# Gate parts ahead of the counts, expert lists inside the last shared product, two shared down sums behind the first turned rows

### What is the reference?

```python
def moe(x, w_router, router_bias, w_eg, w_eu, w_ed, w_sg, w_su, w_sd):
    xt = x.reshape(B * L, D)
    scores = jax.nn.sigmoid((xt @ w_router).astype(F32))
    sel = scores + router_bias.astype(F32)
    ...                                     # best 4 of 8 groups, then the best 8 experts in them
    wsel = wsel / (jnp.sum(wsel, axis=-1, keepdims=True) + 1e-20) * ROUTED_SCALE
    gates = jnp.sum(jax.nn.one_hot(eidx, N_EXPERTS, dtype=F32) * wsel[..., None], axis=1)

    def expert_step(acc, ew):
        wg, wu, wd, gcol = ew
        h = jax.nn.silu(xt @ wg) * (xt @ wu)
        return acc + gcol[:, None] * (h @ wd).astype(F32), None

    acc, _ = lax.scan(expert_step, jnp.zeros((T, D), F32), (w_eg, w_eu, w_ed, gates.T))
    shared = ((jax.nn.silu(xt @ w_sg) * (xt @ w_su)) @ w_sd).astype(F32)
    return (acc + shared).astype(x.dtype).reshape(B, L, D)
```

### What does the change do?

The five instructions that make `TAB` columns 0 to 2 move from behind `colmax` to ahead of `shared(0)` and the counts on VectorE; `colmax` moves behind the first two one-hots. TensorE stops `shared(3)` after four of eight steps, makes both lists, and does the other four. Two of the five sums, (1, 1) and (2, 0), move behind the turned rows of the first pair. VectorE's `shared(1)` keeps its place ahead of the lists' reductions.

```diff
         g.extend(((f"cum{l}",), (f"sh{l}", 3), (f"lists{l}", 0), (f"lists{l}", 1), (f"flag{l}",)))
-        g.extend((f"sum{l}", j, n) for j in range(2) for n in range(2))
-        g.append((f"sum{l}", 2, 0))
+        g.extend(((f"sum{l}", 0, 0), (f"sum{l}", 0, 1), (f"sum{l}", 1, 0)))
         g.extend((f"rows{l}", q) for q in range(2))
+        g.extend(((f"sum{l}", 1, 1), (f"sum{l}", 2, 0)))
         g.append((f"moe{l}",))
...
                 end(last, (f"cum{l}",))
-                shared(3)
+                sh3 = begin((f"sh{l}", 3))
+                for c in range(4):
+                    pe.matmul(sh3[:, 0:T], sg[:, 1, c, P:2 * P], XT[:, c, :], start=(c == 0), stop=False)
...
                 for k in range(2):
                     pe.wait_ge(sem("onehot", l), k + 1)
                     end(meta(k, k, begin((f"lists{l}", k))), (f"lists{l}", k))
+                for c in range(4, KC):
+                    last = pe.matmul(sh3[:, 0:T], sg[:, 1, c, P:2 * P], XT[:, c, :], start=False, stop=(c == KC - 1))
+                end(last, (f"sh{l}", 3))
...
-                for j, (o, r) in enumerate(CH):
-                    for n in range(2 if j < 2 else 1):
-                        ps = begin((f"sum{l}", j, n))
...
+                def open_sum(j, n):
+                    o, r = CH[j]
+                    ps = begin((f"sum{l}", j, n))
...
+                for j, n in ((0, 0), (0, 1), (1, 0)):
+                    open_sum(j, n)
                 pe.wait_ge(sem("flag_ready"), l + 1)
                 go = pe.value_load(flagi[0:1, 0:1], min_val=0, max_val=1)
                 pe.wait_ge(sem("gathered", 0), 8 * PAIRS * l + 16)
                 for q in range(2):
                     end(turn_rows(0, q, begin((f"rows{l}", q))), (f"rows{l}", q))
+                for j, n in ((1, 1), (2, 0)):
+                    open_sum(j, n)
...
+            st.run(dve.tensor_copy(TAB[:, :, :, 0], MR))
+            st.after
+            st.run(TT(MR, MR, TAB[:, :, :, 0], ALU.subtract))
+            st.after
+            st.run(dve.tensor_copy(TAB[:, :, :, 1], MR))
+            st.after
+            st.run(TT(MR, MR, TAB[:, :, :, 1], ALU.subtract))
+            st.after
+            st.run(dve.tensor_copy(TAB[:, :, :, 2], MR))
+
             shared(0)
...
-            st.tell(dve.tensor_reduce(colmax, POS, AX.XY, ALU.max), sem("colmax"))
...
             onehot(0, 0, 0).then_inc(sem("onehot", l), 1)
             onehot(1, 1, 0).then_inc(sem("onehot", l), 1)
+            st.tell(dve.tensor_reduce(colmax, POS, AX.XY, ALU.max), sem("colmax"))
             shared(1)
```

More of the change, by code:

```diff
@@ L1272, in _ @@
                     emptied(pe, (f"sh{l}", 2 + f))
-                for j, (o, r) in enumerate(CH):
-                    for n in range(2 if j < 2 else 1):
-                        ps = begin((f"sum{l}", j, n))
[L1276 to L1284, removed]
+                def open_sum(j, n):
+                    o, r = CH[j]
+                    ps = begin((f"sum{l}", j, n))
+                    for c in range(2):
+                        if j < 2:
+                            pe.matmul(ps, HSf[:, c, o:o + r], WSD[c][:, 512 * n:512 * n + 512], start=(c == 0),
+                                      stop=False, skip_group_check=True)
+                            continue
+                        for q in range(4):
+                            pe.matmul(ps[TS * q:TS * q + TS, 0:256], HSf[:, c, o:o + r], WSD[c][:, 256 * q:256 * q + 256],
+                                      start=(c == 0), stop=False, skip_group_check=True)
+                for j, n in ((0, 0), (0, 1), (1, 0)):
+                    open_sum(j, n)
                 pe.wait_ge(sem("flag_ready"), l + 1)
@@ L2037, in shared @@
                 st.free(TT(HSf[:, f, :], HSf[:, f, :], bank((f"sh{l}", 2 + f))[:, 0:T], ALU.mult), (f"sh{l}", 2 + f))
-            shared(0)
-            full(dve, (f"cum{l}",))
-            ps = bank((f"cum{l}",))
-            st.run(STT(CUM[:, 0:2, :], ps[:, 0:2 * E].rearrange("p (j e) -> p j e", j=2), 1.0, MSK[:, 0:2, :], ALU.add, ALU.mult))
-            st.run(STT(CUM[0:TS, 2, :], ps[0:TS, 2 * E:3 * E], 1.0, MSK[0:TS, 2, :], ALU.add, ALU.mult))
-            st.free(dve.tensor_copy(PT[:, :, SEQ:T], ps[:, 256:256 + 2 * TS].rearrange("p (f t) -> p f t", f=2)), (f"cum{l}",))
[L2046 to L2049, removed]
-            st.tell(dve.tensor_reduce(colmax, POS, AX.XY, ALU.max), sem("colmax"))
             st.after
@@ L2061, in experts_dve @@
             st.run(dve.tensor_copy(TAB[:, :, :, 2], MR))
+            shared(0)
+            full(dve, (f"cum{l}",))
+            ps = bank((f"cum{l}",))
+            st.run(STT(CUM[:, 0:2, :], ps[:, 0:2 * E].rearrange("p (j e) -> p j e", j=2), 1.0, MSK[:, 0:2, :], ALU.add, ALU.mult))
+            st.run(STT(CUM[0:TS, 2, :], ps[0:TS, 2 * E:3 * E], 1.0, MSK[0:TS, 2, :], ALU.add, ALU.mult))
+            st.free(dve.tensor_copy(PT[:, :, SEQ:T], ps[:, 256:256 + 2 * TS].rearrange("p (f t) -> p f t", f=2)), (f"cum{l}",))
+            st.after
+            st.run(TSc(POS[:, 0:2, 0:E], CUM[:, 0:2, :], -1.0, None, ALU.add))
+            st.run(TSc(POS[0:TS, 2, 0:E], CUM[0:TS, 2, :], -1.0, None, ALU.add))
             def onehot(u, pr, off, dst=None):
```

### What did one profiled run look like?

How to read it: one execution, slowest core, us unless ns; L and a number is a source line. 1 busy time by engine, 2 the same in 40 slices (tenths; PEclk the granted TensorE clock), 3 DMA queues, 4 the chain that set the end, 5 groups by cost and what they waited for, 6 DMA issues and landing times.

```text
span 1678.0 us, 21821 instructions
## 1 busy us (share of the span) xinstructions
PE 1597.4 (95%) x7950; PEld 808.1 (48%) x7950; DVE 539.5 (32%) x1320; ACT 340.2 (20%) x689; POOL 144.5 (9%) x221
## 2 busy tenths in 40 slices
PE   8999899999999999999999999989999999999998
PEld 5784544434444443446665755554443444443343
DVE  2235622222222222351343335371222222222225
ACT  2101222211112211231222222012122112221122
POOL 0330100000000000000011011010000000000000
PEclk9969999999999999999999999989999999999999
DMA  9623789999989999953465586587999998999970
GB/s 301 241 82 133 276 335 419 420 420 420 420 354 420 420 420 420 383 205 134 163 238 207 183 282 219 191 322 292 420 421 420 420 419 357 422 420 421 419 294 29
DMA packets 119270, 536.09 MB, mean 319 GB/s; under 512 B 17848, under 2 KB 29368, under 8 KB 69407
## 3 DMA queue, kind: packets, MB, share of 16 engines
q1 hardware_dynamic: 95975, 470.35, 69.8%
q0 software_dynamic: 21360, 61.64, 10.2%
q10 hardware_dynamic: 1872, 3.22, 0.5%
HBM read 526.15 MB, written 23.87 MB: 328 GB/s over the span
## 4 chain that ended last, share of the span: by engine, by line
PE 82%; DMA 11%; DVE 3%; issue 2%; ACT 1%; SPq 1%; POOL 0%; ACTq 0%; DVEq 0%
PE ps L1244 23%; PE ps L1108 12%; PE ps L1086 12%; DMA weights<-in_w_exp_up 11%; PE ps L1258 10%; PE ps L1220 5%; PE ps L1237 3%; PE ps L1216 2%; PE ps L1251 1%; PE ps L1008 1%; PE ps L1097 1%; PE ps L1278 1%; PE ps L986 1%; PE ps L899 1%; PE ps L999 1%
## 5 line engine op out<-in xcount | busy, mean ns | idle before, releaser
L1244 PE MATMUL ps<-weights,x_feat 128*64 128x512 f32 x1984 | 437.8, 593 | 36.5 <-DMA weights<-in_w_exp_up 18.1
L1244 PEld LDWEIGHTS ps<-weights,x_feat 128*64 128x64 f32 x1984 | 147.1, 137 | 320.5 <-issue 317.9
L1258 PE MATMUL ps<-weights,arena 128*64 128x512 f32 x992 | 226.5, 598 | 0.9 <-ACT arena L1442 0.9
L1086 PE MATMUL ps<-x_feat,weights 128*128 128x288 f32 x832 | 211.3, 413 | 1.1 <-ACT x_feat L1442 1.1
L1086 PEld LDWEIGHTS ps<-x_feat,weights 128*128 128x128 f32 x832 | 161.1, 195 | 45.2 <-issue 3.2
L2089 DVE CAST split<-state 128x1024 fp32r<-128x1024 f32 (+1 forms) x66 | 44.8, 678 | 325.2 <-ACT state L1442 325.2
L2086 DVE SCALAR_TENSOR_TENSOR arena<-arena,ps 128x256 f32<-128x256 f32 x64 | 30.8, 481 | 364.3 <-ACT arena L1668 364.3
L2408 POOL DMA_INDIRECT arena<-x_rows,arena x64 | 63.4, 991 | 891.0 <-DVE arena L2079 845.5
L1442 ACT ACTIVATE state<-ps 128x512 f32<-128x512 f32 x132 | 78.8, 597 | 268.4 <-PE ps L1258 261.1
L1108 PE MATMUL ps<-weights,x_feat 128*128 128x512 f32 x288 | 127.0, 596 | 3.0 <-ACT x_feat L1468 3.0
L1258 PEld LDWEIGHTS ps<-weights,arena 128*64 128x64 f32 x992 | 65.7, 136 | 132.2 <-issue 130.9
(11 more groups left out here) (286 smaller groups left out, 1297.9 us busy)
## 6 DMA issues: line engine op xcount, KB each, us to landing
weights<-in_w_exp_gate SPq DMA_DIRECT2D x124, 1024.0 KB
weights<-in_w_exp_up SPq DMA_DIRECT2D x124, 1024.0 KB
weights<-in_w_exp_down SPq DMA_DIRECT2D x124, 1024.0 KB
weights<-in_w_in_c SPq DMA_DIRECT2D x24, 1024.0 KB
arena<-in_state_ret POOLq DMA_DIRECT2D x20, 512.0 KB, 5.5
out_ret_sample<-arena POOLq DMA_DIRECT2D x20, 512.0 KB, 7.0
weights<-in_w_in_a SPq DMA_DIRECT2D x8, 1024.0 KB
weights<-in_w_ple_gate SPq DMA_DIRECT2D x8, 1024.0 KB
```

Source lines behind the costliest of these rows:

```text
L1086: last = pe.matmul(ps[:, 0:T], lhs(c), XT[:, c, :], start=(c == 0), stop=(c == n - 1))
L1244: last = pe.matmul(ps[64 * s:64 * s + 64, :], XGT[u][:, c, 64 * s:64 * s + 64], rhs, start=(c == 0), stop=(c == KC - 1))
L1258: last = pe.matmul(ps[64 * s:64 * s + 64, :], HT[u][:, c, 64 * s:64 * s + 64], wd[s][:, c, 512 * n:512 * n + 512], start=(c == 0), stop=(c ...
```

### What were the times without the change?

| what | before |
|---|---|
| median of three runs | 1681.74 us |
| the profiled execution's own time, its span | 1679.75 us, 1678.0 us |
| TensorE matmuls busy | 1597.4 us (95%) |
| VectorE, ScalarE, GpSimd busy | 539.5 us (32%), 340.2 us (20%), 144.5 us (9%) |
| chain that ended last | TensorE 82%, DMA 11%, VectorE 3% |
| layer 0: the five instructions that make the gates' parts | 194.81 to 197.28 us |
| layer 0: VectorE's wait for the counts, `colmax` | 0.69 us, 0.38 us |
| DMA share, layer 0, 202 to 206, 206 to 210, 210 to 214, 214 to 218 us | 0.92, 0.01, 0.02, 0.07 |
| gathers from issue to landing, all 64: shortest, median, longest | 5.0, 8.4, 9.1 us |

### What was predicted before the run?

TensorE was taken to set the pace in a serial stretch ahead of each layer's expert loop, weight transfers not binding. Per layer 2.8 - 1.1 = 1.7 us later, less 0.1; two layers + 3 on 1681: 1684.0 us, range 1678 to 1690.

### What happened to the run time?

Change in run time: +0.26%.

The changed kernel takes 1686.76 us (median of 20 runs, 1684.4 to 1689.75), the kernel before 1683.09 us (20 runs, 1676.18 to 1686.26). The ratio is 1.0026 with an interval of 1.0017 to 1.0035: slower by 0.26%, about 4.4 us (2.9 to 5.9); the two medians alone lie 3.7 us apart. That is within 0.5%, on the slower side, where the forecast was 3 us.

A forecast was written before the change was run, and what follows sets the result against it.

The forecast's parts named there:

- One-hots some 1.0 us earlier: On VectorE, with gate parts and colmax out of the way, the one-hots start near 196.3 us instead of 197.31.
- The gather's start moved to 202.1 us: In layer 0 the first rows' gather starts at about 202.1 us instead of 200.38.
- VectorE takes its instructions in order: VectorE's shared(1) needs shared(3)'s end, near 200.1 us instead of 197.5, and stands ahead of the lists' reductions and row numbers.
- The landing of the gather in 5.0 us: Gather lands at 207.1 us; TensorE, done with three sums at 206.1, waits about 1 us and turns rows at 207.2.
- The sum: Per layer, first gate and up product 1.7 us later, less 0.1 (211.1 instead of 209.56); two layers: + 3 us.
- Two sums behind the rows for the wait on the copies: On TensorE two sums, 2.8 us, replace 1.1 us of waiting for the copy: first product 1.7 us later.
- The first product's shift stays to the end: The loop's next weights follow the first gate and up product, so its delay stays in each layer.
- its base: The kernel before was taken to have runs that centre near 1681 us.
- The rival: Gathers beside delayed weight transfers land in 8.4 or 9.1 us, adding 3.4 to 4.1 a layer: about 1692; slower: 0.09.

### Why was the prediction right, and where its sum was off?

The main cause of the 0.26% is an order on VectorE. The second half of the last shared product, `shared(3)`, went behind the expert lists on TensorE, but VectorE's product that needs it, `shared(1)`, kept its place ahead of the lists' reductions. So the finished lists waited for the shared product, the gather of the first rows started 1.1 to 1.4 us later where the clock held (9.6 and 9.9 us after the first product of the counts, 8.5 before), it landed 2.0 to 2.1 us later (16.4 and 16.3 us after the counts, 14.3 before), and TensorE had only three sums left to cover it with. With `shared(1)` alone moved behind the reductions, the changed kernel takes 1683.77 us, 1.0003 (0.9991 to 1.0016) of the kernel before, instead of 1.0026 (1.0017 to 1.0035), and the stretch from the counts to the first gate and up product is 18.0 and 17.4 us in the two layers instead of 20.3 and 20.2; it was 17.7 before. With this one move the gather lands 14.1 and 12.8 us after the counts.

- TensorE's work in the stretch is the same before and after, and only its waits differ. Before, in layer 0: 0.55 and 0.29 us for the one-hots and 1.13 for the copied rows, 1.97 in all. In the second of three traces of the changed kernel, in which TensorE keeps its full clock here: 0.95, 0.29, then 0.64 for `shared(1)` and 2.59 for the gather, 4.47. The difference, 2.5 us, is the stretch's 2.6. The wait that the change removes (1.13) is real, and two larger ones take its place.
- One-hots some 1.0 us earlier: right. They start 4.48 us after the counts' first product in the first trace of layer 0, and 3.92 in the second, instead of 5.46. It brings nothing, because the list they lead to isn't read sooner.
- The gather's start moved to 202.1 us, 10.25 after the counts: right in direction and close in size. It was 10.18 in layer 0 of the first trace, and 9.63 and 9.88 in the second, 0.4 to 0.6 sooner than forecast.
- VectorE takes its instructions in order, and this carried the forecast: in the changed kernel the first list's products start at 196.36 us and its reduction at 199.83, 3.5 us later and right behind `shared(1)`, for which VectorE had waited 2.26 us. The Trainium skill, "TensorE: Matmul & The Clock Gate", section "Architectural detail: the array is 16× 32×32, not 1× 128×128", says that VectorE's queue is strictly first in, first out; the trace agrees, with those 3.5 us.
- The landing of the gather in 5.0 us, by which the rows would be turned at 207.2 us "as before": wrong, and this is the term that was mis-sized. The 5.0 belonged to the second gather; the first one, which TensorE waits for, took 5.8 us before and 6.4 to 6.8 in the changed kernel. So the rows are turned 16.46 us after the counts in layer 0 of the second trace instead of 15.42: 1.0 us a layer that the sum left out. The sum also took the landing as a length that moves along with the gather's issue. In the seven traces with the down weights issued ahead of the gather it lands 8.2 to 8.7 us after their issue, and they waited for the end of the split product, 2.1 us later than before; that they set the landing was not tested by itself.
- Two sums behind the rows for the wait on the copies, 1.7 us a layer: right in size. From the rows to the first gate and up product it is 3.81 us at full clock and was 2.29 before, 1.5 more. With all five sums ahead of the rows and the split kept, layer 0 takes 18.8 us: 1.5 less than the changed kernel's 20.3, 1.1 still lost. But the sums' place costs this only while the gather is late; with the gather early the same place is in a stretch of 18.0 and 17.4 us.
- The first product's shift stays to the end: right for layer 1, where from that product to the end it is 540.55 us before and 540.42 after. For layer 0 it is not shown, because the part up to the counts of layer 1 varies by 5.8 us over the eight traces of these kernels.
- The sum was 1.55 us a layer, 3 in all; measured are 2.5 to 2.6 a layer and 4.4 us of the time. The forecast of 1684.0 lies 2.8 us below the measured 1686.76, and 2.1 of them are its base: it took 1681 for the kernel before, which over 20 runs takes 1683.09. The rival, in which gathers beside delayed weight transfers land in 8.4 us or more, did not come at that size; but its mechanism, a longer landing beside later weights, is what the 6.4 to 6.8 us look like.
- Not foreseen: the profiled execution lost another 1.7 us per layer to the clock. The 0.26% doesn't need it: two further traces of the same kernel have these waits at full clock in executions of 1687.12 and 1686.94 us, within 0.6 us of its medians, and take 5.1 and 5.2 us more than the kernel before in the two stretches. How many of the other executions had a fall is not known. With the waits filled by useless products the kernel still takes 1.0022 (1.0009 to 1.0034).

What stays open: which of the shared product's split and the sums' place gives how much of the time. With the product whole again the time was 1.0009 (0.9999 to 1.0019), with the sums ahead 1.0006 (0.9995 to 1.0017). Both lie below the changed kernel's; these intervals don't tell them from each other. By their medians each of the three changes that take one part back alone (`shared(1)` late, the product whole, the sums ahead) removes more than half of the 0.26%, so the loss is no sum of separate parts: by the traces the sums' place costs 1.5 us a layer while the gather is late and nothing that the stretch shows while it is early.

### What carries over to other kernels?

When a producer is moved behind other work on one engine, look at where its consumer stands on the next engine: an instruction that waits there holds up all that is behind it, finished inputs or not. A wait is gone for good only if the work put into it was on the path before; here a wait of 1.1 us for copies was filled, and the sums taken from the front uncovered a DMA wait of 2 us and more. For a DMA that someone waits for, take the landing of that very transfer, not the shortest of its line, and look at which other transfers are issued ahead of it and what they wait for.

### What did the runs show of the hardware?

- The granted clock fell to 1.2 GHz for about 3.4 us behind waits of 2.0 to 2.5 us on TensorE, which cost 1.7 us each time, and it did not fall in another execution of the same kernel with a wait of 2.59 us. In one stretch it came right behind the wait (sums of layer 0, behind 2.42 us), in another behind the earlier of two waits (`shared(3)` in layer 1, behind 2.03 us). What decides it was not found.
- The first gather's landing differs with what is in flight: 5.8 us before in both layers, 6.4 to 6.8 in the changed kernel, 7.2 and 6.0 with `shared(1)` moved, where the gather is issued 0.9 us ahead of the down weights. In the changed kernel the down weights are issued 1.8 to 1.9 us ahead of the gather instead of 2.8, and the DMA engines are full until shortly before it lands (share 0.99 from 204 to 208 us in the second trace, landing at 209.2). With the shared product whole again the gather was issued 1.0 us sooner than before and landed no sooner in layer 0 (14.3 us after the counts) and 0.4 us sooner in layer 1. Counted from the issue of the down weights it is 8.2 to 8.7 us in all seven traces in which they go first. That they are what sets it was not tried alone.
